# Moving the state mixer's angle tables off GpSimd, and applying the norm's inverse root behind the trunk and window-attention products

## What was changed

The tables' angles are no longer made by GpSimd. ScalarE makes the products in 16 operations of 260 columns and adds MAGIC in one of 4160; VectorE does the rest in one operation of 4160, behind the rotation of the queries. The sines stay on ScalarE.

In both trunks and in the window attention, the matmuls take x * weights, made block by block as each block of x is finished. The inverse root multiplies the products instead: on the gate tile (`scale`), on the up tile (`row`, now two operations), in the rotation tables of the window attention, and on its v. The last two parts of the sum of squares are multiplied behind the first gate tile, or behind the first tile of the window attention's projection. The low part of the trunk's input is made by VectorE, not by GpSimd. The final norm stays as it was.

```diff
-                    pool.wait_ge(q_tiles.full, 12)
-                    pool.wait_ge(const_in, 48)
-                    ch.link(nc.gpsimd.tensor_tensor(tab[:, 0], steps[:, :].unsqueeze(1).broadcast_to((P, NT5, LT)),
-                                                    thetaT[:, :].unsqueeze(2).broadcast_to((P, NT5, LT)), ALU.mult))
-                    ch.link(nc.gpsimd.tensor_scalar(tab[:, 1], tab[:, 0], MAGIC, None, ALU.add))
-                    ch.link(nc.gpsimd.tensor_scalar(tab[:, 1], tab[:, 1], MAGIC, None, ALU.subtract))
-                    nc.gpsimd.tensor_tensor(tab[:, 0], tab[:, 0], tab[:, 1], ALU.subtract).then_inc(tab_pool, 1)
...
+                    act.wait_ge(const_in, 48)
+                    for s in range(NT5):
+                        m = nc.scalar.activation(tab[:, 0, s, :], steps[:, :], ACT.Copy, scale=thetaT[:, s:s + 1])
+                    ch.link(m)
+                    nc.scalar.activation(tab[:, 1], tab[:, 0], ACT.Identity, bias=magic[:, 0:1]).then_inc(tab_act, 1)
...
                     dve.sem_inc(q_ready, 1)
+                    dve.wait_ge(tab_act, 3)
+                    V.scalar_tensor_tensor(out=tab[:, 0], in0=tab[:, 1], scalar=MAGIC, in1=tab[:, 0], op0=ALU.subtract, op1=ALU.subtract).then_inc(tab_dve, 1)
...
-                            for k in range(KD):
-                                pool.wait_ge(h_hi_done, k + 1)
-                                nc.gpsimd.tensor_tensor(h_lo[:, k, :], h[:, k, :], h_hi[:, k, :].bitcast(F32), ALU.subtract).then_inc(h_lo_done, 1)
...
-                        for m in (KD - 2, KD - 1):
-                            sum_part(pe, i0, sq0, m, sq[:, m, :], n)
...
+                                if f == 0 and e == 0:
+                                    for m in (KD - 2, KD - 1):
+                                        sum_part(pe, i0, sq0, m, sq[:, m, :], n)
...
+                                    act.wait_ge(tiles.empty["D"], tiles.rank[t_out + m] + 1)
+                                    nc.scalar.activation(h_hi[:, m, :], xv[:, m, :], ACT.Copy, scale=gains[:, g_ffn + m:g_ffn + m + 1]).then_inc(h_hi_done, 1)
...
-                        def normed(i, g0, mask, signal):
-                            r = norm_inverse(dve, i, n, mask)
-                            for k in range(KD):
-                                m = V.scalar_tensor_tensor(out=h[:, k, :], in0=xv[:, k, :], scalar=gains[:, g0 + k:g0 + k + 1], in1=r,
-                                                           op0=ALU.mult, op1=ALU.mult)
+                        def gained(m, g0):
+                            V.tensor_scalar(h[:, m, :], xv[:, m, :], gains[:, g0 + m:g0 + m + 1], None, ALU.mult).then_inc(h_ready, 1)
+
+                        def h_low(m):
+                            dve.wait_ge(h_hi_done, m + 1)
+                            V.scalar_tensor_tensor(out=h_lo[:, m, :], in0=xv[:, m, :], scalar=gains[:, g_ffn + m:g_ffn + m + 1],
+                                                   in1=h_hi[:, m, :].bitcast(F32), op0=ALU.mult, op1=ALU.subtract).then_inc(h_lo_done, 1)
...
+                        def scale(f):
+                            t = t_gu + 2 * f
+                            ins = V.tensor_tensor(gr[:, f % 3, :], tiles.drain(dve, t)[:, 0:n], r, ALU.mult)
+                            tiles.drained(ins, t)
+                            dve.wait_ge(tiles.empty["D"], tiles.rank[t] + 1)
+                            dve.sem_inc(g_done, 1)
...
-                            V.tensor_tensor(rows[:, f % 3, :] if split else a[:, f, :], cb[:, f % 3, :], u[:, 0:n], ALU.mult).then_inc(done, 1)
+                            tiles.drained(V.tensor_tensor(dst, u[:, 0:n], r, ALU.mult), t)
+                            dve.wait_ge(tiles.empty["U"], tiles.rank[t] + 1)
+                            dve.wait_ge(gelu_done, f0 + f + 1)
+                            V.tensor_tensor(dst, dst, cb[:, f % 3, :], ALU.mult).then_inc(row_done if split else a_done, 1)
...
-                    r = norm_inverse(dve, i0, L)
-                    for k in range(KD):
-                        V.scalar_tensor_tensor(out=h[:, k, :], in0=x[:, k, :], scalar=gains[:, 8 + k:9 + k], in1=r, op0=ALU.mult, op1=ALU.mult).then_inc(h_ready, 1)
...
+                    r = norm_inverse(dve, i0, L)
+                    both = lambda ap: ap.unsqueeze(1).broadcast_to((P, 2, L))
+                    ch.link(V.tensor_tensor(rots[:, :, :], rots[:, :, :], both(r), ALU.mult))
...
+                        ch.link(V.tensor_tensor(z_v[:, :, :], z_v[:, :, :], both(r), ALU.mult))
```

More of the change, by code:

```diff
@@ L273, in build @@
         s5par, s5v = esb("s5_par", [P, 3, NT5]), esb("s5_vectors", [P, 16, NT5])
-        steps, thetaT = esb("s5_steps", [P, LT]), esb("s5_theta_turns", [P, NT5])
+        steps, thetaT, magic = esb("s5_steps", [P, LT]), esb("s5_theta_turns", [P, NT5]), esb("magic", [P, 1])
         s5in, s5par_in, ident_in = (sem(n) for n in ("s5_in", "s5_par_in", "ident_in"))
@@ L284, in build @@
         dtv, lr, e1, mag, m128, ar, ai, er, ei, zr, zi, den, v1, v2, v3, v4 = (s5v[:, q, :] for q in range(16))
-        tab_pool = sem("s5_turns_pool")
         chunks = [(PRE, L)] + [(c * 256, 256) for c in range(3)]
@@ L711, in _ @@
                     V.memset(eps2[:, :], EPS * EPS)
+                    V.memset(magic[:, :], MAGIC)
                     V.memset(halfpi[:, :], float(np.pi / 2))
@@ L1266, in _ @@
                     keys(0)
-                    act.wait_ge(tab_pool, 1)
-                    nc.scalar.activation(tab[:, 1], tab[:, 0], ACT.Sin, scale=TURN)
+                    act.wait_ge(tab_dve, 5)
+                    nc.scalar.activation(tab[:, 1], tab[:, 0], ACT.Sin, scale=-TURN)
                     ch.link(nc.scalar.activation(tab[:, 0], tab[:, 0], ACT.Abs))
@@ L1395, in real_part @@
                         if v == 0:
-                            dve.wait_ge(tab_act, 3)
+                            dve.wait_ge(tab_act, 4)
                         dve.wait_ge(re_full, v + 1)
@@ L1570, in build @@
         early.close()
-        x = osb("x", [P, KD, L])
+        x, hb, sq_last = osb("x", [P, KD, L]), osb("x_times_gains", [P, KD, L]), mix[:, KD, :]
+        late_sum = []
         h_ready, half_down = sem("h_ready"), sem("half_down")
-        c_done, conv_done, gelu_done, a_done, small_in = (sem("ffn_" + n) for n in ("gate_tap", "conv", "gelu", "a", "small_in"))
+        c_done, conv_done, gelu_done, a_done, small_in, g_done = (sem("ffn_" + n) for n in ("gate_tap", "conv", "gelu", "a", "small_in", "gate_scaled"))
         hs_n = [0]
@@ L1598, in trunk @@
                 split = not final
-                h = sb("h", [P, KD, n])
+                h, gr = hb[:, :, 0:n], sb("gate", [P, 3, n])
                 if split:
@@ L1605, in trunk @@
                     rows = sb("rows", [P, 3, n])
-                    src_hi_done, src_lo_done, h_raw, h_hi_done, h_lo_done, row_done, a_hi_done = (
-                        sem("split_" + q) for q in ("src_hi", "src_lo", "h_raw", "h_hi", "h_lo", "rows", "a_hi"))
+                    src_hi_done, src_lo_done, h_hi_done, h_lo_done, row_done, a_hi_done = (
+                        sem("split_" + q) for q in ("src_hi", "src_lo", "h_hi", "h_lo", "rows", "a_hi"))
                     RING, S_END = Parts.RING, s_down[layer] + 2 * KD
@@ L1611, in trunk @@
                     a = sb("a", [P, KF, n])
-                sq = sb("sq", [P, KD, n])
+                sq = mix[:, 0:KD, :] if split else sb("sq", [P, KD, n])
                 cb = sb("conv", [P, 3, n])
@@ L1725, in _ @@
                                 sum_part(pe, i0 + 1, sq0 + KD, m - 1, sq[:, m - 1, :], n)
-                        sum_part(pe, i0 + 1, sq0 + KD, KD - 1, sq[:, KD - 1, :], n)
+                        if final:
+                            sum_part(pe, i0 + 1, sq0 + KD, KD - 1, sq[:, KD - 1, :], n)
+                        else:
+                            late_sum.extend((i0 + 1, sq0 + KD))
                     @block.scalar
@@ L1736, in _ @@
                                 if q >= RING:
-                                    square_part(act, t_out, sq0, q - RING, sq[:, q - RING, :], xv[:, q - RING, :])
+                                    m = q - RING
+                                    act.wait_ge(tiles.empty["D"], tiles.rank[t_out + m] + 1)
+                                    nc.scalar.activation(h_hi[:, m, :], xv[:, m, :], ACT.Copy, scale=gains[:, g_ffn + m:g_ffn + m + 1]).then_inc(h_hi_done, 1)
+                                    square_part(act, t_out, sq0, m, sq[:, m, :], xv[:, m, :])
                         else:
@@ L1741, in _ @@
                         norm_root(act, i0, n, D)
-                        if split:
-                            for k in range(KD):
-                                act.wait_ge(h_raw, k + 1)
-                                nc.scalar.copy(h_hi[:, k, :], h[:, k, :]).then_inc(h_hi_done, 1)
                         act.wait_ge(small_in, 32 * layer + 32)
                         def tap(f):
```

(64 more changed lines are left out.)

1 line of the change is left out of this document (removed).

## What the kernel has to compute

```python
for layer in range(2):
    h = rmsnorm(x, norm_mix[layer])
    if layer == 0:                       # state mixer + latent attention
        z = h @ e_w_in; u, xq, xkv, kr = split(z)
        y_s5 = s5_mixer(u, ...)          # needs powers of mag * exp(i*theta)
        o = latent_attention(xq, xkv, kr, pages)
        mix = concat(y_s5, o) @ e_w_out
    else:                                # attention over a sliding window
        q, k, v = split(h @ o_w_in)      # partial rope on q and k
        mix = window_attention(rope(q), rope(k), v) @ o_w_out
    x = x + mix
    h = rmsnorm(x, norm_ffn[layer])      # x * rsqrt(mean(x^2) + eps) * weights
    g, u = h @ w_gate, h @ w_up
    c = conv_b + sum(conv_w[j] * shifted(g, j) for j in range(3))
    x = x + (gelu(c) * u) @ w_down
y = rmsnorm(x, final_norm)
```

## Baseline

| what | us |
|---|---|
| median of 3 runs | 987.25 (986.56 to 989.04) |
| the profiled execution | 986.68, span of its slowest core 984.9 |
| spans of the 8 cores | 975.3 to 984.9 |
| TensorE busy | 889.3 (90%) |
| VectorE, ScalarE, GpSimd busy | 504.2, 350.8, 296.3 |
| GpSimd's four table operations (L934, L936, L937, L938) | 7.1, 11.6, 11.0, 9.2; 147.6 to 186.7 of the span |
| TensorE waits at the start of the last trunk's gate products (L1706) | 3.1 |
| DMA, stretch 860 to 900 | 293 GB/s, 84% of the queues' time |

### One profiled run, no edit

One profiled execution on the slowest core, in us unless ns is written; L12 is line 12 of the kernel. 1 busy time (PEld: TensorE's weight loads), 2 busy tenths in 40 slices (PEclk: granted clock), 3 DMA queues, 4 the chain that ended last, 5 costly groups with the idle time before them and its releaser, 6 DMA issues. The chain is left out here.

```text
span 984.9 us, 15547 instructions; the slowest of 8 cores (975.3 to 984.9 us)
## 1 busy us (share of the span) xinstructions
PE 889.3 (90%) x6333; PEld 770.1 (78%) x6333; DVE 504.2 (51%) x996; ACT 350.8 (36%) x672; POOL 296.3 (30%) x192
## 2 busy tenths in 40 slices
PE   4999988399999999999969799999998988899995
PEld 4978876286676676676759699999998867899995
DVE  3644669778966976852253554444222482322201
ACT  4758132413313323323444455555432042222101
POOL 0358509735432100210025645554652000000000
PEclk9999997599999999999979799999999988899998
DMA  8543461012212202420226435454555451588784
GB/s 229 148 139 96 151 171 23 16 49 71 60 43 65 66 1 80 128 72 23 97 79 225 160 116 185 171 175 153 165 168 165 124 170 47 198 294 290 264 258 132
DMA packets 38191, 129.63 MB, mean 132 GB/s; under 512 B 7456, under 2 KB 17732, under 8 KB 30600
## 3 DMA queue, kind: packets, MB, share of 16 engines
q1 hardware_dynamic: 32232, 110.81, 35.2%
q0 software_dynamic: 5888, 17.83, 6.3%
HBM read 126.96 MB, written 1.09 MB: 130 GB/s over the span
## 5 line engine op out<-in xcount | busy, mean ns | idle before, releaser
L1077 PE MATMUL ps_bank<-sb_queries,sb_s_powers 97*128 97x260 f32 (+5 forms) x512 | 142.9, 397 | 7.3 <-ACT sb_s_powers L1221 3.8
L177 POOL TENSOR_TENSOR sb_trunk_weights_lo<-sb_stream_raw,sb_trunk_weights_hi 128x1024 fp32r<-128x1024 f32 (+2 forms) x46 | 113.4, 2465 | 108.7 <-ACT sb_trunk_weights_hi L170 108.7
L1077 PEld LDWEIGHTS ps_bank<-sb_queries,sb_s_powers 97*128 97x128 f32 (+1 forms) x512 | 92.0, 197 | 39.6 <-issue 16.0
L170 ACT CAST sb_trunk_weights_hi<-sb_stream_raw 128x2048 fp32r<-128x2048 f32 (+2 forms) x46 | 75.6, 1645 | 91.0 <-PE ps_bank L188 87.2
L186 PE MATMUL ps_bank<-sb_trunk_h_hi,sb_trunk_weights_lo 128*128 128x262 f32 x352 | 102.7, 292 | 5.5 <-POOL sb_trunk_h_lo L1661 5.5
L177 DVE TENSOR_TENSOR sb_trunk_weights_lo<-sb_stream_raw,sb_trunk_weights_hi 128x1024 fp32r<-128x1024 f32 (+2 forms) x46 | 50.4, 1098 | 101.3 <-ACT sb_trunk_weights_hi L170 101.3
L187 PE MATMUL ps_bank<-sb_trunk_h_hi,sb_trunk_weights_hi 128*128 128x262 f32 x352 | 101.4, 288 | 0.0
L188 PE MATMUL ps_bank<-sb_trunk_h_lo,sb_trunk_weights_hi 128*128 128x262 f32 x352 | 101.2, 287 | 0.0
L315 POOL DMA_INDIRECT sb_stream_raw<-cache_T,sb_page_rows x64 | 69.2, 1082 | 76.3 <-PE ps_bank L1003 62.4
L1706 PE MATMUL ps_bank<-sb_trunk_h,sb_stream_raw 128*128 128x132 f32 x704 | 82.2, 282 | 3.1 <-DVE sb_trunk_h L1795 3.1
L1706 PEld LDWEIGHTS ps_bank<-sb_trunk_h,sb_stream_raw 128*128 128x128 f32 x704 | 82.1, 195 | 3.3 <-issue 3.3
(11 more groups left out here) (422 smaller groups left out, 1944.5 us busy)
## 6 DMA issues: line engine op xcount, KB each, us to landing
sb_stream_raw<-f_w_gu SPq DMA_DIRECT2D x44, 1024.0 KB, 5.1
sb_stream_raw<-f_w_down SPq DMA_DIRECT2D x32, 704.0 KB, 5.1
sb_stream_raw<-e_w_out SPq DMA_DIRECT2D x8, 768.0 KB, 5.6
sb_stream_raw<-o_w_in SPq DMA_DIRECT2D x6, 1024.0 KB, 6.1
sb_stream_raw<-o_w_out SPq DMA_DIRECT2D x4, 1024.0 KB, 6.0
sb_x_chunk<-x SPq DMA_DIRECT2D x6, 512.0 KB, 8.5
sb_s_turns<-w_uq SPq DMA_DIRECT2D x4, 576.0 KB, 8.7
sb_e_w_in_u<-e_w_in SPq DMA_DIRECT2D x3, 512.0 KB, 13.0
```

What stands on the lines that cost most here:

```text
L170: self.nc.scalar.copy(self.hi[:, n % self.RING, 0:width], self.stream.raw[:, n % SLOTS, 0:width]).then_inc(self.hi_done, 1)
L177: where.tensor_tensor(self.lo[:, n % self.RING, cols], self.stream.raw[:, n % SLOTS, cols], self.hi[:, n % self.RING, cols].bitcast(F32), ...
L1077: mm = MM(out[:, c0:LT], kaug[0:rows, hh, kb * P:(kb + 1) * P], qaug[0:rows, h, c0:LT], start=True, stop=kb < 5)
```

## Forecast, written ahead of the run

TensorE, busy 90% of the span, was taken to bound the kernel, the gain being its idle time and the low clock behind it. 24 + 9 + 5 + 3 = 41, less 1 for DMA waits, gave 947 us, range 939 to 959.

## On the chip

The kernel now needs 4.0% less time.

| | before | after |
|---|---|---|
| median of 4 runs, us | 988.14 (986.56 to 991.09) | 949.77 (947.63 to 1081.24) |
| the profiled execution, us | 986.68 | 947.63 |
| spans of the 8 cores, us (median) | 975.3 to 984.9 (980.1) | 935.7 to 945.8 (941.7) |
| mean granted clock of the cores | 0.946 to 0.954 | 0.966 to 0.970 |

Ratio after to before 0.9601, interval 0.9564 to 0.9639: faster, by 39.4 us at that ratio. The forecast was 947, 939 to 959.

What follows compares the result with a forecast made beforehand.

Steps and rivals of the forecast that it cites:

- The wait of 20.1 us goes: Layer 0 attention: six rotation operations shrink from about 38 to about 9 us, so TensorE's 20.1 us wait goes.
- The forecast's attention as a whole, 24 us: Layer 0 attention: the 20.1 us wait and 4 to 5 us of low clock go, together 24 us.
- How the wait arose: Layer 0 attention: while GpSimd makes the angles, four VectorE products of 32x1048 take 5.55 us each, estimated 1.4 without.
- The clock behind that wait, 4 to 5 us: Layer 0 attention: 11 us at clock 0.50 behind the wait should mostly run at 2.4 GHz, 4 to 5 us more.
- First trunk, 9 us forecast: First trunk's norm: 5.5 us wait, 1.5 before it and about 3 of clock go, about 1 left: 9 us.
- about 1 us for the last low part: First trunk's norm: about 1 us is left for the last low part, within the 9 us gain.
- Window attention, 5 us forecast: Window attention's norm: the 3.8 us wait goes but for a barrier, with some clock: 5 us.
- Last trunk, 3 us forecast: Last trunk: the 3.1 us wait gives 3 us or a little less, as the weights' DMA may take part back.
- The longer chain behind each gate tile: Gate tiles: additional scalings run on half-idle VectorE behind a ring of tiles, at no cost.
- A rival forecast: Gate tiles: the longer chain costs some 1.1 us on each of 44, 48 us in all, ending at 995 us; slower 0.02.
- less 1 for DMA: Whole kernel: 1 us taken off the summed gain of 41 us for DMA waits.

Runs made afterwards that it cites:

- run 11: Not a run label: the words come from "TensorE had run 11 us at a granted clock of 0.50", a duration in the kernel before.
- GpSimd's spare work: Changed kernel, plus 16 GpSimd operations of 128x1040 on a spare buffer ahead of its page fetches; VectorE waits for the last before the first group's maxima: 963.28 us.

## Review

### Why the prediction was right, and where its sizes were off

**The main cause.** The kernel went from 988.14 to 949.77 us (ratio 0.9601, that is 39.4 us) because TensorE lost its idle times at four places and most of the low clock behind them; the largest was a wait of 20.1 us in the attention of layer 0, which came from GpSimd's long instructions holding VectorE's products of two SBUF operands. With only the angles moved from GpSimd to ScalarE and VectorE the kernel took 969.45 us, and the attention stage fell from 347.6 to 325.0 us (medians of the cores); with only the norms changed it took 969.97 us, and the stages from the first trunk to the last down product fell in sum by some 20 us. The parts don't interact: each stage of the full kernel is within about 1 us of the same stage in the kernel that has only that part.

**The wait of 20.1 us goes: right.** The forecast read that VectorE's rotation of the queries (about 38 us in six operations) would shrink to about 9 us and that the latent query would be ready before the key products end. They took 7.5 us (six of 1.24 to 1.25), the idle time is zero, and the stage from the first key product to the latent query fell from 29.4 to 9.1 us. The new table operations took 10.3 us on ScalarE (about 10 forecast) and 4.5 on VectorE (5.5 forecast), without a wait of TensorE for them. The forecast's attention as a whole, 24 us, came out at 22.6.

**How the wait arose: half right.** The forecast saw rightly that GpSimd's table operations lengthened VectorE's products, but took a mean of 5.55 us for four products as the length of each. They took 1.25, 9.82, 1.25 and 9.89 us: an operation that started just behind the start of a GpSimd instruction of 9 to 12 us came to its end only about when that instruction did. Cutting the same GpSimd work into instructions of a quarter of the length, and changing nothing else, removed the wait (the six operations 14.1 us instead of 38.5), while GpSimd worked 43.4 us instead of 38.9. So the length of the GpSimd instruction counts, not the sum of its work. The Trainium skill, page "SBUF — State Buffer", says in the section "Who interferes with whom" that a VectorE instruction with two SBUF inputs contends with a GpSimd instruction that reads SBUF, and in the section "Summary: rules for kernel authors" that the second one to issue is fully blocked until the first finishes. The trace agrees in the main: 9.8 us for a product that started 0.4 us behind the start of an instruction of 11.0 us, 1.25 for one that started 0.7 us ahead of the recorded end of such an instruction. It does not agree in the ends: the two operations held by GpSimd's tensor_tensor ended 1.1 us behind its recorded end, as a full block with the product's own time behind it gives, but the two held by its tensor_scalar ended 0.76 us ahead of it. The offsets are the same on all eight cores, so this is no scatter; why it is so, or whether it lies in how GpSimd's end is recorded, no run shows.

**The clock behind that wait, 4 to 5 us: right in its place, partly taken back later.** After the wait TensorE had run 11 us at a granted clock of 0.50 on one core; now it ran at 1.00 there, and from the latent query to the sample's small products the cores took 238.1 instead of 243.6 us in the median (4.5 us less in the mean). The step that failed is that this gain was counted as final. Behind 36 matmuls of one column for the sample token, TensorE fell to 1.2 GHz on seven of eight cores, for up to 13.7 us, where before it did so on none; that cost 1.7 us in the median, 2.7 in the mean and 6.7 on the two worst. With 32 of these 36 left out, the stretch took 254.7 to 254.9 us on every core instead of 255.8 to 262.5. The products had not changed; they only came at another time. With the last trunk's wait put back and the attention left as it is, the same burst cost up to 9.8 us, on all eight cores. The Trainium skill, page "TensorE: Matmul & The Clock Gate", section "What's actually happening", says that the gate watches activity in free-running windows, so that the same kernel shows different numbers of slow matmuls. That fits a slow part that is long on two cores, short on five and missing on one, in the same execution; why moving the tables makes it likely (it happened on all eight cores with the tables moved alone, on none with the norms changed alone, on three with the tables left on GpSimd in short instructions) is not shown by any run.

**First trunk, 9 us forecast: 7.2.** The output products up to the first gate product took 8.4 us less, but the gate and up products 1.2 more. The failed term is "about 1 us for the last low part". It was 2.8 us, and low clock behind it, which the forecast had counted as gone. The timeline of core 5 of the kernel after shows why:

```profile
531.99 3.38 POOL L177 TENSOR_TENSOR sb_trunk_weights_lo<-sb_stream_raw,sb_trunk_weights_hi 128x1024 fp32r<-128x1024 f32 x1 [1.36 <-ACT sb_trunk_weights_hi L170]
...
533.09 2.57 DVE L1801 SCALAR_TENSOR_TENSOR sb_trunk_h_lo<-sb_x,sb_gains,sb_trunk_h_hi 128x262 fp32r<-128x262 f32 x1
...
535.71 0.39 PE L186 MATMUL ps_bank<-sb_trunk_h_hi,sb_trunk_weights_lo 128*128 128x262 f32 x1 [2.79 <-DVE sb_trunk_h_lo L1801]
```

The operation that makes the last low part takes 0.62 us at the block before; here it lasts 2.57 us, until GpSimd's instruction is over. It is the same hold as in the attention, now on the path because the change gave this operation to VectorE.

**Window attention, 5 us forecast: 4.7.** The stage before it gave 4.2, the stage itself 0.5; a barrier of 0.9 us is what is left.

**Last trunk, 3 us forecast: 7.5, the term that was mis-sized most.** The forecast counted the wait of 3.1 us and let the weights' DMA take part of it back. Missing were the last sums of squares and the idle time around them (the gap was 3.8 to 4.4 us in all), the low clock behind the gap, which was counted at the other norms but not here, and nearly 2 us of low clock at the start of the output products, which the kernel after lacks on half of its cores for no reason that a run shows. With the wait alone put back into the changed kernel, the idle time cost 3.8 us and the clock behind it 2.0. The DMA took back little: on the slowest core of each kernel the down products waited 2.4 us for weights instead of 1.1, and in the median the down products took as long as before (44.5 us against 44.4).

**The longer chain behind each gate tile: rightly left at zero.** A rival forecast had 1.1 us for each of 44 gate tiles, 48 us in all. The gate and up products of the first trunk took 1.2 us more in sum, with the wait for the last low part among them, and those of the last trunk 2.4 us less; on the slowest core TensorE waited for no scaled tile. VectorE's records cover 30.7 of 34 us in the first trunk's gate products instead of 16.2, part of it time in which it was held, so little room is left there.

In sum: attention 22.6 (24 forecast), first trunk 7.2 (9), window attention 4.7 (5), last trunk 7.5 (3, less 1 for DMA), and 2 us later at the start, where no part of the change lies. That gives 40 us; the time fell by 39.4. So the forecast total of 40 was met in part by luck: three terms were too high (by 1.4, 1.8 and 0.3 us) and one too low by some 5.

### What to carry to other kernels

Before a mean is used, look at the single operations: two of 1.25 us and two of 9.8 us have the mean of a slowdown that never happened, and only the single ones say that the length of the other engine's instruction is what counts. Where GpSimd and VectorE must work at the same time on SBUF operands, short GpSimd instructions let VectorE through, but the engine that needs their result then waits as long as before or longer: GpSimd took 43.6 us for the table here instead of 39.3, and ScalarE waited 19.7 us for it instead of 15.4. An idle time of TensorE of 3.8 us on the path cost half as much again (2.0 us) by the clock behind it, so a scale factor that can be applied behind the products is worth more than the wait that the profile shows.

### What the runs showed of the hardware that was not expected

- A VectorE operation with two SBUF operands that started 0.4 to 1 us after a GpSimd instruction of 9 to 12 us lasted 9.8 to 9.9 us; where one such instruction gave way to the next it lasted 1.25 us. Behind GpSimd instructions of 2.4 to 3.2 us (128x1040) the longest took 2.98 us. Held operations ended 1.1 us behind GpSimd's tensor_tensor and 0.76 us ahead of the recorded end of its tensor_scalar, on all eight cores.
- A burst of 36 one-column matmuls over 2.1 us, with TensorE busy before and behind it, was followed by a stretch at 1.2 GHz on seven cores of eight in the kernel after (up to 13.7 us), on all eight in two others (up to 20.5 us), on three with the tables in pieces, on four with GpSimd's spare work, and on none in the kernel before and with the norms changed alone, which issue the same burst later.
- With GpSimd's spare work ahead of the page fetches, VectorE idled 8 to 15 us on cores 4 to 7, and 0.5 on cores 0 to 3, ahead of operations that wait for no other engine; what held them is open.
